# A new instruction order at the begin of each channel mixer, and first rows transposed tile by tile into eight banks

### What does this kernel compute?

```python
def pool_mixer(h, w_pool, b_pool, scale):        # four groups of 256 features, windows 2, 4, 8, 16
    ...
        pooled = window_sum / count - hf[:, :, sl]
        y = jnp.einsum('btc,cd->btd', pooled, w_pool[gi].astype(jnp.float32)) + b_pool[gi].astype(jnp.float32)
    ...

def swiglu_ffn(h, w_gate_up, w_down):            # D_FF = 2816
    gu = jnp.einsum('btd,df->btf', h, w_gate_up)
    g, u = gu[..., :D_FF], gu[..., D_FF:]
    return jnp.einsum('btf,fd->btd', jax.nn.silu(g) * u, w_down)

def trunk(x, ...):
    for i in range(DEPTH):                       # DEPTH = 2
        h = rms_norm(x, norm_mix[i])
        if i % N_MIXERS == 0:
            x = x + pool_mixer(h, ...)
        else:
            x = x + attention_mixer(h, ...)
        h = rms_norm(x, norm_ffn[i])
        x = x + swiglu_ffn(h, ffn_w_gate_up[i], ffn_w_down[i])
    return x
```

### Which lines change?

At the start the six loads of small vectors are issued on ScalarE's queue, a square root on a constant is run ahead of the first squares, every landed tile of 128 rows is transposed at once into all eight banks, DVE makes the vector constants ahead of the norms, ScalarE moves six chunks and DVE two (four and four before), and the split of the first pooling weights stands ahead of the first pooled splits. In each channel mixer units 0 to 2 have a new order on TensorE, ScalarE and DVE, and the loop begins with unit 3 on all of them. The order of the high splits on ScalarE and that of the low splits on DVE may now differ, so two tables give the places that the waits count to. `block_sums` and `pair_sums` take a list of parts, so that one part can be issued without the others; their arithmetic is as before.

```diff
+        MOVED_ACT = 6
...
-        EARLY = {0: (1, 3, 5, 5, 2, 2, 4), 1: (6, 10, 11, 12, 13, 7, 14), 2: (8, 15, 16, 16, 17, 9, 18)}
+        EARLY_HI = {0: (1, 3, 5, 5, 2, 2, 4), 1: (6, 9, 11, 12, 13, 7, 14), 2: (8, 15, 16, 16, 17, 10, 18), 3: (19, 21, 22, 22, 20, 20, 23)}
+        EARLY_LO = {0: (1, 3, 5, 5, 2, 2, 4), 1: (6, 9, 11, 12, 13, 7, 14), 2: (8, 16, 15, 15, 17, 10, 19), 3: (18, 20, 21, 21, 22, 22, 23)}
+        def split_place(table, layer, i, p):
+            if i in table:
+                return N_SPLIT * layer + table[i][p]
+            return N_SPLIT * layer + 19 + 5 * (i - 3) + (0, 1, 2, 2, 3, 3, 4)[p]
         def split_no(layer, i, p):
-            if i < 3:
-                return N_SPLIT * layer + EARLY[i][p]
-            return N_SPLIT * layer + 19 + 5 * (i - 3) + (0, 1, 2, 2, 3, 3, 4)[p]
+            return split_place(EARLY_LO, layer, i, p)
         def bank_of(i):
...
-            for row, src in ((V_MIX, norm_mix.rearrange("l (c p) -> (l c) p", p=P)),
-                             (V_FFN, norm_ffn.rearrange("l (c p) -> (l c) p", p=P)),
-                             (V_PB, pool_b.rearrange("l g (c p) -> (l g c) p", p=P)),
-                             (V_PS, pool_scale.rearrange("l (c p) -> (l c) p", p=P)),
-                             (V_QG, q_gain), (V_KG, k_gain)):
-                sp.dma_start(vec_in[row:row + src.shape[0], :], src).then_inc(vec_landed, 16)
             sp.dma_start(band[:, :, :, :], band_tab).then_inc(band_landed, 16)
...
-            def turn_x(b, chunks):
+            def turn_first():
+                pe.wait_ge(vec_landed, 6 * 16)
+                pe.transpose(bank[KC - 1][:, 0:N_VEC], vec_in[:, :], ident[0:N_VEC, 0:N_VEC]).then_inc(vec_turned, 1)
+                for i in range(NT):
+                    pe.wait_ge(x_in[i], 16)
+                    for c in range(KC):
+                        if i == 0 and c == KC - 1:
+                            pe.wait_ge(vec_ready, 1)
+                        ins = pe.transpose(bank[c][:, i * P:(i + 1) * P], xin[0][:, i, c * P:(c + 1) * P], ident[:, :])
+                        if i == NT - 1:
+                            ins.then_inc(x_turned, 1)
+            def turn_x(chunks):
                 if chunks[0] == 0:
                     for i in range(NT):
-                        pe.wait_ge(x_in[NT * b + i], 16)
+                        pe.wait_ge(x_in[NT + i], 16)
                 for c in chunks:
-                    q = KC * b + c
-                    if b == 0 and c == 4:
-                        pe.wait_ge(vec_landed, 6 * 16)
-                        pe.transpose(bank[0][:, 0:N_VEC], vec_in[:, :], ident[0:N_VEC, 0:N_VEC]
-                                     ).then_inc(vec_turned, 1)
-                    if b == 1 and c < 4:
+                    if c < 4:
                         pe.wait_ge(m_x, 4 + c + 1)
-                    elif c >= 4:
-                        pe.wait_ge(x_moved, 4 * b + c - 3)
+                    else:
+                        pe.wait_ge(x_moved, MOVED_ACT + c - 3)
                     for i in range(NT):
-                        ins = pe.transpose(b_down[c % 4][:, i * P:(i + 1) * P], xin[b][:, i, c * P:(c + 1) * P],
+                        ins = pe.transpose(b_down[c % 4][:, i * P:(i + 1) * P], xin[1][:, i, c * P:(c + 1) * P],
                                            ident[:, :])
                     ins.then_inc(x_turned, 1)
...
                     pe.wait_ge(m_lo, q - 2)
-                elif q == 0:
-                    pe.wait_ge(vec_ready, 1)
+                else:
+                    pe.wait_ge(x_moved, q + 1)
                 for i in range(NT):
...
-                        pe.wait_ge(x_moved, KC * b + 4)
-                        pe.wait_ge(x_moved_dve, 4)
+                        pe.wait_ge(x_moved, KC * b + MOVED_ACT)
+                        pe.wait_ge(x_moved_dve, KC - MOVED_ACT)
                     parts = []
                     for k in range(2):
...
                 sum_square(1, c, bank[3])
-            turn_x(1, range(4))
+            turn_x(range(4))
             for c in range(4, KC):
                 sum_square(1, c, bank[3])
-            turn_x(1, range(4, KC))
+            turn_x(range(4, KC))
             wide(1, 0, bank[3])
             pool(1, 3)
...
                 gate_up(layer, 1, 2)
+                gate_up(layer, 0, 5)
                 gate_up(layer, 2, 1)
-                gate_up(layer, 0, 5)
+                gate_up(layer, 1, 5)
                 gate_up(layer, 2, 2)
-                gate_up(layer, 1, 5)
                 gate_up(layer, 0, 6)
                 gate_up(layer, 0, 3)
                 gate_up(layer, 1, 6)
@@ -822,15 +830,18 @@
                 gate_up(layer, 0, 4)
                 gate_up(layer, 1, 7)
                 gate_up(layer, 1, 4)
-                for i in range(2, NF):
-                    if i > 2:
-                        gate_up(layer, i, 1)
+                gate_up(layer, 2, 6)
+                gate_up(layer, 2, 5)
+                gate_up(layer, 2, 7)
+                gate_up(layer, 2, 3)
+                gate_up(layer, 2, 4)
+                for i in range(3, NF):
+                    gate_up(layer, i, 1)
                     gate_up(layer, i, 5)
                     gate_up(layer, i, 6)
                     gate_up(layer, i, 3)
...
+            for row, src in ((V_MIX, norm_mix.rearrange("l (c p) -> (l c) p", p=P)),
+                             (V_FFN, norm_ffn.rearrange("l (c p) -> (l c) p", p=P)),
+                             (V_PB, pool_b.rearrange("l g (c p) -> (l g c) p", p=P)),
+                             (V_PS, pool_scale.rearrange("l (c p) -> (l c) p", p=P)),
+                             (V_QG, q_gain), (V_KG, k_gain)):
+                act.dma_start(vec_in[row:row + src.shape[0], :], src).then_inc(vec_landed, 16)
             act.wait_ge(eps_made, 2)
+            nc.scalar.activation(n_inv[:, 0:1], epst[:, 0:1], ACT.Sqrt)
             def token_root(b):
...
                 act.wait_ge(x_turned, KC * b + c + 1)
-                nc.scalar.activation(x[:, c, tok(b)], b_down[c % 4][:, :], ACT.Identity,
+                src = b_down[c % 4] if b else bank[c]
+                nc.scalar.activation(x[:, c, tok(b)], src[:, :], ACT.Identity,
                                      bias=vec[:, V_BS + c:V_BS + c + 1]).then_inc(x_moved, 1)
...
             act.wait_ge(vec_ready, 2)
-            for c in range(4):
+            for c in range(MOVED_ACT):
                 move_x(0, c)
+            gained_hi(0)
             pooled_hi(0, 0)
             pooled_hi(0, 1)
-            gained_hi(0)
             pooled_hi(0, 2)
             pooled_hi(0, 3)
...
                 k = 2 * layer + 1
+                w_split(layer, 1, G_A11)
+                root(k, 1, bank[3])
                 snap_p1(layer, 0)
-                root(k, 1, bank[3])
-                w_split(layer, 1, G_A11)
                 w_split(layer, 1, G_A12)
+                snap_p1(layer, 1)
                 t1_hi(layer, 0)
-                snap_p1(layer, 1)
+                t1_hi(layer, 1)
                 w_split(layer, 2, G_A11)
-                for j in range(1, 4):
-                    t1_hi(layer, j)
+                t1_hi(layer, 2)
                 act.wait_ge(h_full, 16 * layer + 12)
                 keep_wide(k, 1, bank[5])
+                t1_hi(layer, 3)
+                w_split(layer, 1, G_S1)
+                snap_p5(layer, 0)
                 w_split(layer, 2, G_A12)
+                t2_hi(layer, 0)
+                t2_hi(layer, 1)
+                t2_hi(layer, 2)
                 snap_p1(layer, 2)
-                t2_hi(layer, 0)
-                snap_p5(layer, 0)
-                w_split(layer, 1, G_S1)
-                for j in range(1, 4):
-                    t2_hi(layer, j)
-                for j in range(4):
-                    b22_hi(layer, j)
+                t2_hi(layer, 3)
+                b22_hi(layer, 0)
+                b22_hi(layer, 1)
+                b22_hi(layer, 2)
+                b22_hi(layer, 3)
+                snap_u2(layer, 0)
+                t3_hi(layer, 0)
+                w_split(layer, 1, G_S2)
+                t3_hi(layer, 1)
+                t3_hi(layer, 2)
+                w_split(layer, 1, G_S4)
+                t3_hi(layer, 3)
+                snap_u2(layer, 1)
+                t4_hi(layer, 0)
                 snap_p5(layer, 1)
-                snap_u2(layer, 0)
-                w_split(layer, 1, G_S2)
-                for j in range(4):
-                    t3_hi(layer, j)
-                w_split(layer, 1, G_S4)
-                snap_u2(layer, 1)
-                for j in range(4):
-                    t4_hi(layer, j)
+                w_split(layer, 1, G_S3)
+                t4_hi(layer, 1)
+                t4_hi(layer, 2)
+                t4_hi(layer, 3)
+                w_split(layer, 1, G_A22)
+                w_split(layer, 2, G_S1)
                 silu_1(layer, 0)
-                w_split(layer, 1, G_S3)
```

(237 more changed lines are left out.)

6 lines of the change are left out of this document (removed).

### What did one profiled run look like?

One profiled execution on the slowest core, in us unless ns is written; L12 is line 12 of the kernel. 1 busy time (PEld: TensorE's weight loads), 2 busy tenths in 40 slices (PEclk: granted clock), 3 DMA queues, 4 the chain that ended last, 5 costly groups with the idle time before them and its releaser, 6 DMA issues.

```text
span 1773.2 us, 21489 instructions
## 1 busy us (share of the span) xinstructions
PE 1720.2 (97%) x7993; PEld 1429.5 (81%) x7993; DVE 1161.2 (65%) x1638; ACT 751.6 (42%) x1147; POOL 133.0 (8%) x108
## 2 busy tenths in 40 slices
PE   7989999999999999999999999899999999999998
PEld 6867888888888888888887788678888888888887
DVE  5586656656657765656778876975665665576744
ACT  5543333333333335445566564443333333343332
POOL 1010000000000003023123212200000000000000
PEclk9899999999999999999999999999999999999999
DMA  5004333323357333333121113032342332493333
GB/s 175 25 0 131 123 104 95 119 90 96 124 196 273 95 101 94 95 101 108 49 60 54 37 48 95 24 125 89 98 133 90 97 118 90 150 336 101 95 99 116
DMA packets 185786, 188.43 MB, mean 106 GB/s; under 512 B 8354, under 2 KB 138452, under 8 KB 185684
## 3 DMA queue, kind: packets, MB, share of 16 engines
q1 hardware_dynamic: 112884, 150.36, 26.0%
q10 hardware_dynamic: 72800, 36.70, 7.2%
HBM read 137.23 MB, written 44.56 MB: 103 GB/s over the span
## 4 chain that ended last, share of the span: by engine, by line
PE 87%; DVE 7%; issue 2%; ACT 2%; DMA 1%; POOL 0%; SPq 0%; DVEq 0%; ACTq 0%; POOLq 0%
PE bank L751 43%; PE bank L776 24%; PE bank L583 14%; PE bank L960 2%; PE bank L596 1%; PE bank L913 1%; DVE raw_max L2194 1%; PE bank L661 1%; PE bank L888 1%; DVE ring L1773 1%; DVE f_t L1699 1%; DVE aw L1651 1%; DVE nmax L2200 1%; PE bank L645 1%; DMA raw<-in_ffn_w_gate_up 0%
## 5 line engine op out<-in xcount | busy, mean ns | idle before, releaser
L751 PE MATMUL bank<-h_T,ring 128*128 128x512 f32 x2112 | 503.8, 391 | 13.4 <-DVE ring L1773 7.2
L751 PEld LDWEIGHTS bank<-h_T,ring 128*128 128x128 f32 x2112 | 396.9, 188 | 101.3 <-issue 9.2
L776 PE MATMUL bank<-a,w 128*128 128x512 f32 x1848 | 421.1, 389 | 1.4 <-DVE a L1847 1.4
L776 PEld LDWEIGHTS bank<-a,w 128*128 128x128 f32 x1848 | 346.4, 188 | 73.7 <-issue 2.2
L751 PE MATMUL bank<-h_B,ring 128*128 128x512 f32 x1584 | 387.7, 394 | 6.6 <-DVE ring L1773 6.2
L751 PEld LDWEIGHTS bank<-h_B,ring 128*128 128x128 f32 x1584 | 301.1, 191 | 71.2 <-DVE ring L1773 7.0
L1773 DVE TENSOR_TENSOR ring<-raw,ring 128x512 fp32r<-128x512 f32 (+1 forms) x180 | 146.1, 813 | 49.0 <-ACT ring L1178 48.6
L1178 ACT CAST ring<-raw 128x512 fp32r<-128x512 f32 (+1 forms) x180 | 128.8, 718 | 76.2 <-PE bank L751 54.7
L1843 DVE TENSOR_TENSOR w<-wd_A,w 128x1024 fp32r<-128x1024 f32 x72 | 82.8, 1150 | 102.3 <-ACT w L1249 102.3
L1249 ACT CAST w<-wd_A 128x1024 fp32r<-128x1024 f32 x72 | 70.8, 983 | 178.9 <-PE bank L776 178.9
L583 PE MATMUL bank<-half_hi,aw 128*128 128x512 f32 x320 | 112.6, 404 | 0.0
(11 more groups left out here) (179 smaller groups left out, 2042.3 us busy)
## 6 DMA issues: line engine op xcount, KB each, us to landing
act_d<-tmp SPq DMA_DIRECT2D x154, 256.0 KB, 3.3
raw<-in_ffn_w_gate_up ACTq DMA_DIRECT2D x70, 512.0 KB, 4.1
raw<-act_d SPq DMA_DIRECT2D x70, 512.0 KB, 3.6
wd_A<-in_ffn_w_down SPq DMA_DIRECT2D x40, 512.0 KB, 8.5
raw<-in_attn_w_qkv SPq DMA_DIRECT2D x24, 512.0 KB, 4.0
raw<-in_ffn_w_gate_up SPq DMA_DIRECT2D x18, 512.0 KB, 4.2
raw<-in_attn_w_o SPq DMA_DIRECT2D x16, 512.0 KB, 4.0
tmp<-tmp SPq DMA_DIRECT2D x80, 64.0 KB, 2.0
```

Source lines behind the costliest of these rows:

```text
L751: ins = pe.matmul(out[:, :], w, m, start=k in (1, 2, 5) and j == 0 and t == 0, stop=k in (2, 3, 4) and j == 3 and t == 2, skip_group_check ...
L776: ins = pe.matmul(banks[m][:, :], w, h, start=q in (0, 1, 3) and first and t == 0, stop=q in (1, 5, 6) and jj == NBLK - 1 and t == 2, skip ...
```

### How fast was the old version?

| what | value |
|---|---|
| time, median of three | 1778.37 us (1777.09 to 1778.73) |
| the profiled execution: its own time | 1775.06 us |
| its span in the trace | 1773.2 us |
| mean granted TensorE clock | 0.989 |
| TensorE matmuls busy | 1720.2 us, 97% |
| DVE busy | 1161.2 us, 65% |
| ScalarE (ACT) busy | 751.6 us, 42% |

### What did the forecast say?

The prediction took TensorE, busy 97% of the span, to bound the kernel. It summed 4.5 us for the start and 4 + 4 for the layer begins to 12.5 us less, taken down a little to 1767 us, range 1759 to 1775.

### What happened to the run time?

Change in run time: -1.1%.

The changed kernel takes 1757.44 us (median of four, 1756.0 to 1759.22) against 1777.78 us, a ratio of 0.9892 with a 95% interval of 0.9874 to 0.9909: about 20 us faster.

What follows compares the result with a forecast made beforehand.

Steps and rivals of the forecast that it cites:

- the two begins: Start of the channel mixer in each layer, where TensorE waits for splits and sums; 3 to 5 us expected per layer.
- The start: Before the first mix: transposes hide under ScalarE's squares and the table load is done early; 4 to 5 us off.
- the six moves: At the start: said to stay in line, with the weight splits and the pooled splits; no size given.
- The first part of a layer begin: Before 122.74 us in layer 0: about 10 of some 14 us lost; DVE has the same work in either order.
- five or so DVE operations: In the layer begin: the new order only puts these, about 0.65 us each, behind what TensorE wants.
- The last part: After 136.6 us: ScalarE's snapshot of unit 2, behind splits awaiting a 4.22 us load, goes ahead; 3 to 5 us per layer.
- The risk named: Layer begins: T1 wanted after unit 1's two products; 8 us lost per layer against 4.5 gained, 1790 us; slower chance 0.07.

### Why the forecast had the direction right and the size wrong

The main cause is the match of two orders. In each channel mixer's begin DVE is the full engine (19.13 of 20 us in a stretch of the kernel before), and the changed kernel lets TensorE ask for the moving sides and the weight splits in the order in which DVE has them. With the new orders of DVE and ScalarE kept, but the first two products of unit 2 each asked for one place sooner again, as before, the kernel took 1770.65 us, a ratio of 0.9976 to the kernel before, where the whole change has 0.9892. So most of the gain hangs on that match. The new order of the channel mixers without the new start had a ratio of 0.9900. In the profiled executions the two begins, from their first product to the start of the last of unit 2, got 11.4 and 10.8 us shorter, where 4 and 4 were forecast. TensorE's new order with DVE's old one was not run.

- **The start was forecast at 4.5 us; alone it gave 1.9 us by the medians (1776.47 to 1774.55), not to be told from nothing (ratio 0.9991, 0.9975 to 1.0007).** The forecast took for granted that each tile is transposed as it lands, under ScalarE's squares. But ahead of the first tile in TensorE's list stands the transposition of the small vectors, which waited for their loads until 7.86 us, so the 32 transpositions ran to 14.0 us and the moves began at 13.33 instead of 13.97 us. The forecast also named the six moves as part of the line that stays and did not charge for them: they took 3.58 us in it, where one move of 0.70 us had stood, against the 3.68 us of transpositions that left it. The first mix began 1.3 us sooner. That the vectors alone hold the transpositions back is read from the trace; no kernel with their transposition moved was run.
- **The first part of a layer begin was forecast to give nothing of its own, since DVE has the same work in either order; this is the step that failed.** The forecast counted some 10 us lost in this part and took none of them off. From the first product to the end of the fifteenth it went from 54.7 to 47.4 us in layer 1, 7.3 us, and from 54.8 to 46.9 in layer 0, 7.9 us, of which 2.4 are a first product that ran at the low clock in the profiled execution of before (5.37 us against 3.01). The same work on DVE is no bound if TensorE waits for the wrong piece of it. In layer 1 the waits of this part fell from 6.1 us (3.52 + 0.57 + 0.23 + 1.81) to 2.3 us (1.54 + 0.18 + 0.24 + 0.30), and the rest, 7.3 - 3.8 = 3.5 us, goes for the most part with matmuls that no longer ran slow behind a wait (5.49 us for 12 and 7.30 for 24 before, against about 2.9 and 5.6). The forecast had seen that five or so DVE operations move behind what TensorE wants, and did not add them up: four of them, moved behind the split that TensorE waited for, with nothing else changed in the kernel before, gave a ratio of 0.9960, 6 to 7 us, in layer 1 by 1.81 us of wait and 1.6 us of slow matmuls behind it.
- **The last part was forecast at 3 to 5 us per layer; it gave 3.5 (18.4 to 14.9 us in both layers), but not for the reason named, so the size was met by luck.** The reason named was ScalarE's snapshot behind splits that wait for a load. With the snapshot alone moved ahead of them the time was the same, ratio 1.0000 (0.9985 to 1.0015): its wait of 0.74 us went, and DVE's addition behind it was waited for 1.21 instead of 0.78 us. Of the four waits of this part in layer 1 before (0.78, 1.56, 0.74 and 0.78 us) only the first is left. The change makes the sums of unit 2's weights sooner, which goes with the 1.56 us, and it also gives TensorE another order in unit 2: B22's product now stands between T3's and T4's, so the addition that T4's product needs is done meanwhile. None of this was tried alone; that it carries the 3.5 us is argued from the two traces.
- **The risk named was that T1 wanted directly after unit 1's two products would cost two products per begin.** It was the other way round: T1 in that place cost 0.18 + 0.24 + 0.30 us of waits, part by part, and with the old places of unit 2's two products against DVE's new order, TensorE waited 4.17 and 3.30 us for them. The second of these waits TensorE had caused itself: its late T1 product kept a ring place occupied, for which ScalarE waited 9.24 us and DVE behind it 6.80. In the changed kernel TensorE ran behind T1 from 1125.79 to 1153.77 us without a recorded wait.
- **The clock.** Slow matmuls come behind waits: 5.49 us for 12 matmuls behind 3.52 us, nearly twice the 2.9 us of others and so for the most part at the lower of the clock's two levels (1.2 instead of 2.4 GHz), and about 3 us when the wait was filled with products that are thrown away. The granted clock was 0.83 in the stretch with the waits and 1.00 at the same distance into the begin after the change. The Trainium skill, TensorE: Matmul & The Clock Gate, in Part 1: The HAM clock gate, says that "the default state is throttled, and activity releases the throttle"; this trace agrees as far as these figures go. Not every wait is paid twice, though: in the kernel before, 24 matmuls took 7.30 us behind 1.81 us of waiting in layer 1 and 5.72 us behind 1.84 in layer 0. Filling the wait of 3.52 us alone saved nothing (ratio 1.0016): the next wait, 2.03 us, came in its place, and the matmuls behind that one were slow, 7.33 us for 24. The time came back only with the order on both engines.

### What carries over to other kernels?

Where one engine is full and feeds another, compare the two lists item by item: the consumer should ask in the order in which the producer finishes, and anything of the producer that is not asked for next belongs behind it. Look at the way back too: a consumer that asks late also frees places late, and here that left the full engine idle for 6.80 us. "The same work in either order" bounds the end of the work, not the waits on the way. And before a wait near the end of a chain is given the credit, look at what ends the wait right behind it: here that was an addition on DVE, and the wait for it grew by 0.43 of the 0.74 us saved.

### What did the runs show of the hardware?

The granted clock of one and the same stretch differed from trace to trace: between 40 and 60 us five kernels with the same instructions up to there (the old start) had 0.91 three times, 0.83 and 0.66, and three kernels with the new start 0.91, 0.83 and 0.67. The one-column sums of squares run there: in the changed kernel 32 of them took 3.6 us at the upper of TensorE's two levels (2.4 GHz), and the next 32 took 6.8 us at the lower (1.2 GHz). The Trainium skill, in the same Part 1 of TensorE: Matmul & The Clock Gate, says that the number of slow matmuls at the start of one kernel varies from run to run; these traces show the like further in. The kernel before ranged from 1769.32 to 1780.69 us in one session, so the span of one execution says little about the 5 us forecast for the start.
